# The spatial product behind the second linear product in the first gate slab, and the samples' spatial matmul at the end of that product

## What was changed

In the order of TensorE's units the first gate slab has B, U, Z in place of B, Z, U; the other seven keep B, Z, U. In all eight slabs the samples' spatial matmul is issued behind the 48 matmuls of U and not ahead of them. In the first slab it now waits for lb of tile 8 itself. The orders of VectorE and ScalarE are as they were.

```diff
--- before.py
+++ after.py
@@ -55,7 +55,8 @@
                 o.append(("mb",))
     for n in CXBU:
         c = int(n[2])
-        o += [("C", c), ("I", c)] if n[:2] == "cx" else [("B", c), ("Z", c), ("U", c)]
+        o += [("C", c), ("I", c)] if n[:2] == "cx" else (
+            [("B", c), ("Z", c), ("U", c)] if c else [("B", c), ("U", c), ("Z", c)])
         if n in V_AFTER:
             o += [("V", V_AFTER[n], 0), ("V", V_AFTER[n], 1)]
     for jj in range(8):
@@ -661,10 +662,13 @@
                 elif kind in ("B", "U"):
                     a = take_set(u)
                     wb = slab(("bu", u[1]))
+                    m = linear(a, wb, 0 if kind == "B" else P, X)
                     if kind == "U":
-                        e.matmul(a[:, 0, NW:NW + P], lhsT=Y[:, u[1], NPR:TO], rhs=WsT[:, 1, u[1] // 2, :], start=True,
-                                 stop=True)
-                    linear(a, wb, 0 if kind == "B" else P, X).then_inc(pe_unit, 1)
+                        if u[1] == 0:
+                            e.wait_ge(dve_op, DVE["lb", 8])
+                        m = e.matmul(a[:, 0, NW:NW + P], lhsT=Y[:, u[1], NPR:TO], rhs=WsT[:, 1, u[1] // 2, :], start=True,
+                                     stop=True)
+                    m.then_inc(pe_unit, 1)
                 elif kind == "Z":
 
                     c = u[1]
```

## What the kernel has to compute

```python
def chunk_spatial_gate(u, v, w_s, b_s):     # chunks of 128 positions; samples have 8
    mask = jnp.tril(jnp.ones((L, L), dtype=bool))
    ws = jnp.where(mask, w_s[:, :L, :L], 0).astype(v.dtype)
    vc = v.reshape(n, nc, L, A_GROUPS, A_GROUP_DIM)
    z = jnp.einsum("gts,bcsgd->bctgd", ws, vc) + b_s[:, :L].T[None, None, :, :, None]
    return u * z.reshape(n, t, A_WIDTH)

def mem_kv(mem, g_mem, w_k, w_v):
    mn = rmsnorm(mem, g_mem)
    return mn @ w_k, mn @ w_v               # reshaped to heads

def layer(x, ...):
    xn = rmsnorm(x, norm_mix_g)
    u, v, bg, cg, xin, ga, gb = jnp.split(xn @ w_in, IN_SPLITS, axis=-1)
    v = layernorm(v, ln_v_g, ln_v_b)
    y_a = chunk_spatial_gate(u, v, w_spatial, b_spatial)
    conv, conv_state = causal_dwconv(cg * xin, conv_prev, conv_w)
    y_b = bg * conv
    merged = jax.nn.sigmoid(ga) * (y_a @ w_branch_a) + jax.nn.sigmoid(gb) * (y_b @ w_branch_b)
    h = x + merged @ w_mix_out
    h = h + cross_attn(rmsnorm(h, norm_x_g), k_mem, v_mem, w_q, w_x_out)
    h = h + jnp.square(jax.nn.relu(rmsnorm(h, norm_mlp_g) @ w_up)) @ w_down
```

## The kernel as it stood

| | |
|---|---|
| time, median of 3 runs | 2261.46 us |
| profiled execution | 2263.43 us |
| its span (slowest core; the others 2248.9 to 2259.6) | 2261.6 us |
| TensorE busy (matmul) | 2170.0 us, 96% |
| VectorE busy | 952.2 us, 42% |
| ScalarE busy | 329.7 us, 15% |
| linear product L609, share of the chain that ended last | 63% |
| memory-value product L724, share of that chain | 1% |

### One profiled run, no edit

The page is one execution under the profiler, slowest core; times in us unless marked ns, Lnnn a source line. Parts: engine busy times, 40 slices in busy tenths (PEclk is TensorE's granted clock), DMA queues, the critical chain, the costliest instruction groups (busy, mean ns, idle before and its releaser), DMA issues.

```text
span 2261.6 us, 37213 instructions; the slowest of 8 cores (2248.9 to 2261.6 us)
## 1 busy us (share of the span) xinstructions
PE 2170.0 (96%) x15758; PEld 1418.7 (63%) x15758; DVE 952.2 (42%) x1065; ACT 329.7 (15%) x488; POOL 149.2 (7%) x284
## 2 busy tenths in 40 slices
PE   4999999999999999999999899999999999999994
PEld 2656666666666666655665566776677667766783
DVE  1272423232222221125436423762377227722676
ACT  2530100100110112211112411001100110011110
POOL 0000000000000010122222000000000000000000
PEclk8999999999999999999999999999999999999997
DMA  8645455544445496489999133443344434433444
GB/s 203 147 87 96 80 99 93 97 83 91 87 82 101 82 194 148 84 138 168 165 157 154 31 74 69 81 76 60 72 75 75 75 65 75 80 64 73 75 75 168
DMA packets 51281, 226.18 MB, mean 100 GB/s; under 512 B 6192, under 2 KB 8624, under 8 KB 32304
## 3 DMA queue, kind: packets, MB, share of 16 engines
q0 software_dynamic: 40320, 189.06, 48.4%
q1 hardware_dynamic: 10800, 34.75, 4.7%
HBM read 400.63 MB, written 12.20 MB: 183 GB/s over the span
## 4 chain that ended last, share of the span: by engine, by line
PE 92%; DMA 3%; DVE 2%; issue 1%; ACT 1%; DVEq 0%; SPq 0%; ACTq 0%; POOLq 0%
PE PS L609 63%; PE PS L956 19%; DMA Z<-xT 2%; PE PS L641 2%; PE PS L724 1%; PE PS L712 1%; PE PS L762 1%; PE PS L873 1%; DVE BIG L1553 1%; DMA UW<-cv 1%; PE PS L785 1%; PE PS L847 0%; PE PS L799 0%; PE PS L837 0%; ACT UW L995 0%
## 5 line engine op out<-in xcount | busy, mean ns | idle before, releaser
L609 PE MATMUL PS<-BIG,wbuf 128*128 128x384 bf16 (+1 forms) x3840 | 634.9, 327 | 1.2 <-ACT UW L1084 1.2
L609 PE MATMUL PS<-Z,wbuf 128*128 128x384 bf16 x3648 | 599.0, 327 | 0.0
L609 PEld LDWEIGHTS PS<-BIG,wbuf 128*128 128x128 bf16 x3840 | 375.6, 98 | 253.4 <-issue 2.6
L609 PEld LDWEIGHTS PS<-Z,wbuf 128*128 128x128 bf16 x3648 | 355.7, 98 | 234.2 <-issue 2.3
L956 PE MATMUL PS<-M,wbuf 128*128 128x288 bf16 x2048 | 261.5, 286 | 0.1
L609 PE MATMUL PS<-M,wbuf 128*128 128x384 bf16 x1344 | 228.5, 326 | 4.1 <-DVE BIG L1386 1.9
L956 PEld LDWEIGHTS PS<-M,wbuf 128*128 128x128 bf16 x2048 | 200.3, 98 | 51.1 <-issue 0.3
L1467 DVE SCALAR_TENSOR_TENSOR UW<-PS,rbc 128x1152 f32<-128x1152 f32 x64 | 86.9, 1357 | 325.1 <-PE PS L609 316.0
L956 PE MATMUL PS<-UW,wbuf 128*128 128x288 bf16 x1536 | 199.7, 286 | 0.0
L1133 ACT ACTIVATE M<-UW 128x1152 bf16<-128x1152 f32 x64 | 74.5, 1164 | 748.8 <-DVE UW L1467 748.8
L609 PEld LDWEIGHTS PS<-M,wbuf 128*128 128x128 bf16 x1344 | 127.3, 97 | 85.3 <-issue 6.0
(11 more groups left out here) (192 smaller groups left out, 1307.5 us busy)
## 6 DMA issues: line engine op xcount, KB each, us to landing
wbuf<-w_up POOLq DMA_DIRECT2D x32, 1024.0 KB, 8.1
wbuf<-w_down POOLq DMA_DIRECT2D x32, 1024.0 KB, 8.0
Z<-xT SPq DMA_DIRECT2D x16, 577.0 KB, 10.6
BIG<-xT SPq DMA_DIRECT2D x16, 576.0 KB, 7.8
y<-BIG SPq DMA_DIRECT2D x16, 576.0 KB, 5.7
wbuf<-w_cx POOLq DMA_DIRECT2D x8, 1024.0 KB, 9.6
wbuf<-w_v POOLq DMA_DIRECT2D x8, 1024.0 KB, 12.2
wbuf<-w_bu POOLq DMA_DIRECT2D x8, 1024.0 KB, 10.5
```

Source lines behind the costliest of these rows:

```text
L609: m = e.matmul(a[:, t, 0:w], lhsT=wb[:, k0 + k, col:col + P], rhs=src[:, k0 + k, t * NW:t * NW + w], start=(k == 0), stop=(k == nk - 1))
```

## Measured

The edit hardly moved the run time (-0.26%).

The changed kernel takes 2256.12 us (median of 11 runs) beside 2261.7 us before (median of 11); the ratio is 0.9974, with a 95% interval of 0.9965 to 0.9984, so it is faster by 3.6 to 7.9 us. Medians further down are over the runs in which no die was held at a lower clock: 2255.71 against 2261.35 us here.

A forecast was written before the change was run, and what follows sets the result against it. TensorE was taken to bound the kernel, busy for 96% of the span. Removing the 3.5 us wait and the clock's fall, less a new 1.0 us gap, summed to 4.1 us: 2257.4 us predicted, range 2256.2 to 2259.4.

The forecast's parts named there:

- the prediction's sum: First gate slab: the memory-value product starts at 169.4 us, not 173.5, a gain of 4.1 us.
- the 3.5 us of idle time would go: First gate slab: the second linear product fills TensorE's wait for the last cast, ending at 167.9 us, after the cast's 163.2.
- the clock would stay up: First gate slab: no clock fall without the 3.5 us gap, and none expected after the new gap of 1.0 us.
- a new wait of about 1.0 us would come: After the first gate slab's spatial product: the memory-value product writes banks VectorE still reads, a new gap of 1.0 us.
- moving the samples' matmul in the other seven slabs is near zero: Other seven gate slabs: only their sample matmul is moved, with an effect near zero.
- a linear product might wait for its weights: Strongest way to a slower kernel: crowded slab loads cost some 5 us; with other losses 2265 us; slower has chance 0.03.
- The step that failed: From the first gate slab on: no other TensorE gap, later transfers move along, no later row absorbs 4 us.
- The forecast of 0.18%: Whole kernel: 2257.4 us, 0.18% under before; chances: faster by over 0.2% 0.30, within 0.2% 0.67, slower 0.03.

## Looking back

### Why the prediction was right in the slab and too small in the sum

The main cause is the first gate slab, as forecast. Before, TensorE stood idle for 3.5 us until VectorE's last cast, and then ran the next 57 matmuls partly at half clock; after, the second linear product fills this time. From the start of the cx slabs to the end of the memory-value product behind the first gate slab TensorE's time shrank from about 60 us (59.9 to 60.2) to 56.0 us, by 3.9 to 4.2 us on each of the eight cores, where the prediction's sum was 4.1. The kernel as a whole went from 2261.7 to 2256.12 us, ratio 0.9974 (0.9965 to 0.9984), and when both kernels ran once more the ratio was 0.9979 (0.9969 to 0.9989).

Point by point:

- That the 3.5 us of idle time would go was right. It was only possible because both parts were changed: with the samples' matmul moved and the old order the time stayed (ratio 0.9999), and with the new order but that matmul ahead of the product it rose by 1.5 us (2264.45 against 2262.93 us), with the old wait and the new one together.
- That the clock would stay up was right, and that the idle time was what lowered it was shown: with the gap filled by 21 matmuls without use, the cast still ending last, no core's clock fell there, and the kernel took 1.6 us less (2261.30 against 2262.93 us). About 1.5 us of the 4.05 belong to the clock and 2.5 us to idle time. The page "TensorE: Matmul & The Clock Gate" of the Trainium skill, in its section "Terms", puts the cost of a throttled stretch at its length times the share of the clock that is lost; by that rule a stretch of 3.4 us at half clock costs 1.7 us, an estimate, and the traces agree, with 1.68 us between the same 24 matmuls on one core in the two kernels.
- That a new wait of about 1.0 us would come ahead of the memory-value product was right, 0.93 us, and no clock's fall came with it on any of the eight cores.
- That moving the samples' matmul in the other seven slabs is near zero was right. Their rows have the same durations in another order, and moved alone in all eight slabs it left the time where it was (2262.95 against 2262.93 us).
- That a linear product might wait for its weights did not come true: behind the slab no such wait of TensorE is among those of the profile after.
- The step that failed is the one that said that from the first gate slab on TensorE's chain has no other gap, and that everything later moves along. What the stages behind the slab add to the gain stood at zero in the sum. It measured 0.7 us in the mean over all cores when both kernels ran once more (4.7 us less in all, 4.1 of it in the slab), and as much with the change in the first slab alone, with standard errors of 0.4 and 0.2 us. On the slowest core it was 0.7 us in the later medians, 1.6 us in the first ones and 2.8 us on core 6 between the two profiled executions. TensorE does wait there: on core 6 before for 1.0 and 2.0 us at the start of the attention stage, for 1.8 us in three pieces for loads of the samples' memory values, and for 3.7 and 3.3 us at about 1265 and 1275 us. Behind the waits of the attention stage the clock falls on some cores and not on others, for 1.7 us. In the three profiled executions 4.1 us earlier 1 core of 24 had such a fall, in the five others 22 of 40. Of core 6's 2.8 us, 1.7 are such a fall and 0.7 are shorter waits for the memory values. The three cores with this fall in the profile before, at 2257.2, 2259.6 and 2261.6 us, are the three slowest, but they were also among the last four to reach the cx slabs (113.3, 116.2 and 116.8 us; the others 107.3 to 113.8), so the fall adds to a lateness they already had.
- The range was missed by 0.08 us at its lower end, 2256.2 against 2256.12, less than the noise of the comparison, which puts the gain between 3.6 and 7.9 us. The later comparison has 2256.38 us beside 2261.18. The forecast of 0.18% put the higher chance on "within 0.2%"; the ratios are 0.26% and 0.21%, and the intervals of both hold 0.2%.

When 4.4 us of TensorE work were put back into the changed kernel's first slab it took 2261.30 us beside 2261.18 us for the kernel before, and 7 of its 8 cores had the fall in the attention stage. So nothing fixed remains elsewhere. What stays open is why the attention stage's clock falls less often in the kernels that come to it 4.1 us earlier, and whether that would hold in many more executions: each kernel has only one profiled execution, and no run took these falls away by themselves. The falls of the clock in the product for v, ahead of the cx slabs and so ahead of every change (3 cores before, 1 after, but 3 again when the changed kernel ran once more), show how much such counts scatter.

### What to carry to other kernels

When TensorE waits for another engine's last result, look for a product further down its list that doesn't need it, and check each small matmul that is issued at that product's head: one 0.06 us matmul would have cost the whole gain. Price the gap as its idle time plus what the lowered clock costs behind it, here 2.5 and 1.5 us after the new wait is taken off. Where a product starts behind a wait and no longer behind other matmuls, compare ends and not starts; here the difference was 0.16 us. On eight cores put the clock falls of the later stages into the range, on both sides, since the slowest core decides and a fall is worth 1.7 us. Give the mean over the cores beside the slowest one, as it follows a local gain more closely.

### What the runs showed of the hardware

A TensorE wait of 3.4 to 3.5 us lowered the granted clock from 1.00 to half (2.4 to 1.2 GHz) on 8 of 8 cores in each of the three kernels that had it at the first gate slab, for 3.4 us or 6.8 us. A wait of 0.9 us lowered it on none of the 32 cores that had it without the long one, and a wait of 1.2 us ahead of the cx slabs on none of 64. Between these it differs from core to core. Waits of 1.0 and 2.04 us with 2.8 us of matmuls between them, in the attention stage, lowered it on 22 of 64 cores, and a wait of 2.03 us in the product for v on 24 of 64. I had not expected the same program with the same waits to fall on one core and not on its neighbour, nor the falls to follow a shift of the whole stage by 4.1 us.
